# Norm parameters and gate biases added through TensorE, and the order of the gather groups changed, in a hybrid attention and PEER block

**Profile.** The page is one execution under the profiler, slowest core; times in us unless marked ns, Lnnn a source line. Parts: engine busy times, 40 slices in busy tenths (PEclk is TensorE's granted clock), DMA queues, the critical chain, the costliest instruction groups (busy, mean ns, idle before and its releaser), DMA issues.

```text
span 1889.4 us, 15409 instructions
## 1 busy us (share of the span) xinstructions
PE 1365.8 (72%) x4740; PEld 797.2 (42%) x4740; DVE 1358.2 (72%) x3063; ACT 373.6 (20%) x862; POOL 588.4 (31%) x525
## 2 busy tenths in 40 slices
PE   8988757997998863687767674877776565555564
PEld 7855553874664631243346321433454221111111
DVE  0324178778475688868677999778577989888887
ACT  0133011113442112344010111542011120000000
POOL 0000023333322322434332452434333344444441
PEclk9989888998998887798888886888988787777877
DMA  6331669998889977898999899989999898999995
GB/s 241 136 132 56 228 251 421 411 420 334 325 364 418 390 292 299 352 399 324 419 420 418 347 380 383 379 333 414 416 419 411 340 394 350 422 422 422 421 421 247
DMA packets 100226, 659.86 MB, mean 349 GB/s; under 512 B 10544, under 2 KB 11056, under 8 KB 23344
## 3 DMA queue, kind: packets, MB, share of 16 engines
q0 software_dynamic: 73728, 536.90, 69.9%
q1 hardware_dynamic: 26416, 121.98, 16.4%
HBM read 656.74 MB, written 2.10 MB: 349 GB/s over the span
## 4 chain that ended last, share of the span: by engine, by line
PE 39%; DVE 28%; DMA 23%; issue 5%; ACT 2%; POOL 1%; DVEq 0%; POOLq 0%; SPq 0%; ACTq 0%
DMA ring<-in_uv,idx_cur 20%; PE bank L1257 13%; DVE ring L841 11%; PE bank L1288 4%; PE bank L1087 4%; PE bank L1228 4%; PE bank L1214 3%; DVE y_dve L861 3%; PE bank L1096 2%; PE bank L1202 2%; PE bank L1185 2%; PE bank L1138 2%; DMA wbuf<-in_w_chunks 1%; POOL ring L533 1%; PE bank L1167 1%
## 5 line engine op out<-in xcount | busy, mean ns | idle before, releaser
L533 POOL DMA_INDIRECT ring<-in_uv,idx_cur x512 | 583.9, 1140 | 1003.8 <-PE bank L1257 902.0
L841 DVE CUSTOM_DVE_ANT_0 ring<-ring,h_cur 128x1024 f32<-128x1024 f32 x512 | 611.0, 1223 | 149.0 <-DMA ring<-in_uv,idx_cur 144.2
L1257 PE MATMUL bank<-ring,diag 128*128 128x512 f32 x628 | 355.6, 718 | 207.7 <-DVE diag L858 145.2
L1257 PE MATMUL bank<-ring,proj 128*128 128x512 f32 x620 | 359.7, 733 | 198.5 <-DVE proj L858 124.1
L1257 PEld LDWEIGHTS bank<-ring,proj 128*128 128x128 f32 x620 | 136.0, 231 | 404.2 <-DVE proj L858 173.0
L1257 PEld LDWEIGHTS bank<-ring,diag 128*128 128x128 f32 x628 | 135.0, 226 | 406.1 <-DVE diag L858 192.2
L861 DVE SCALAR_TENSOR_TENSOR y_dve<-ring,wts,y_dve 128x1024 f32<-128x1024 f32 x200 | 256.2, 1281 | 1.9
L1030 ACT ACTIVATE gelu<-dots 128x2 f32<-128x2 f32 x256 | 51.5, 203 | 964.1 <-DVE dots L841 963.5
L651 DVE TENSOR_REDUCE negmax<-bank 128x1 f32<-128x512 f32 x64 | 42.8, 688 | 81.9 <-PE bank L1138 81.5
L521 POOL COPY idx_cur<-idx_new 128x64 int32<-128x64 int32 x8 | 4.1, 510 | 268.0 <-DVE idx_new L832 268.0
L850 DVE TENSOR_TENSOR wts<-gelu,gate_cur 128x2 f32<-128x2 f32 x256 | 41.3, 161 | 63.5 <-ACT gelu L1030 61.5
(11 more groups left out here) (156 smaller groups left out, 1362.7 us busy)
## 6 DMA issues: line engine op xcount, KB each, us to landing
wbuf<-in_w_chunks SPq DMA_DIRECT2D x36, 1024.0 KB, 10.1
proj<-in_w_chunks SPq DMA_DIRECT2D x28, 1024.0 KB, 11.4
ring<-in_w_in SPq DMA_DIRECT2D x17, 1024.0 KB, 5.1
wbuf<-in_w_in SPq DMA_DIRECT2D x12, 1024.0 KB, 9.0
ring<-in_uv,idx_cur POOLq DMA_INDIRECT x512, 11.6
wbuf<-in_b_gate SPq DMA_DIRECT2D x4, 1024.0 KB, 7.4
work<-in_w_chunks SPq DMA_DIRECT2D x16, 256.0 KB, 11.2
proj<-in_ln SPq DMA_DIRECT2D x4, 1024.0 KB, 9.3
```

The lines of the kernel that those rows point to most:

```text
L533: nc.gpsimd.indirect_dma_start(out=slot(n), out_offset=None, in_=uv_d, in_offset=bass.IndirectOffsetOnAxis(ap=idx_cur[:, i:i + 1], axis=0) ...
L841: ins = v.tensor_tensor_reduce(out=u, in0=u, in1=h_cur[:], scale=1.0, scalar=0.0, op0=ALU.mult, op1=ALU.add, accum_out=dots[:, n % STAGED: ...
L1257: ins = t_.matmul(bank[j][:], diags[n % STAGED], slot(n)[:, D + j * 512:D + (j + 1) * 512], start=False, stop=False, skip_group_check=True)
```

**Starting point.**

- Device time, median of 3 runs: 1891.07 us (1889.52 to 1892.79)
- Device time of the profiled execution: 1891.61 us
- Span of the profiled execution: 1889.4 us
- TensorE busy: 1365.8 us (72%)
- VectorE busy: 1358.2 us (72%)
- ScalarE busy: 373.6 us (20%)
- GpSimd busy: 588.4 us (31%)
- Moved by DMA: 659.86 MB, mean 349 GB/s
- of it by the 512 gathers: 536.90 MB
- Chain that ended last, by engine: TensorE 39%, VectorE 28%, DMA 23%, issue 5%

**Computes.**

```python
proj = x @ w_in                     # q/k/v of both attentions, 2 x 1024 gate logits
ya = gqa_attention(...)             # 8 query heads, 2 kv heads, rms norm, rotary
yb = diff_attention(...)            # 4 heads, two softmaxes each, sub-norm
gates = jax.nn.sigmoid(gate_logits + b_gate).reshape(B, S, 2, D)
merged = gates[:, :, 0, :] * (ya @ w_proj_a) + gates[:, :, 1, :] * (yb @ w_proj_b)
h = layer_norm(DN_ALPHA * x + merged @ w_out, ln1_g, ln1_b)
# PEER: 8 heads, top 16 of 128 x 128 experts for each token
q = (h @ w_query); s = q . sub_keys; sv, si = top_k(s, 16)
cv, ci = top_k(all sums of the two halves, 16); gates = softmax(cv)
u = u_table[experts]; a = sum(h * u); w = gelu(a) * gates
y = sum over the 128 chosen experts of w * v_table[experts]
out = layer_norm(DN_ALPHA * h + y, ln2_g, ln2_b)
```

**Change tried.** Three inputs were loaded as broadcasts to 128 partitions in each block (gate bias, first norm's and second norm's gain and bias, 1 MB each). They are now loaded once, as rows on four partitions, and TensorE spreads them into PSUM as products of a row of ones with them. The gate bias is one more product at the end of each gate tile's accumulation, and the two VectorE additions go. The norm is written as ((x - mean) * gain) * (1/std) + bias in two VectorE operations that read gain and bias from PSUM. h, the indices and the gates have two buffers each, in place of copies at the end of a round and of GpSimd's copy of the indices. `y_dve` begins as ALPHA * h, written by ScalarE, in place of zeros. The list `ORDER` changes: attention and expert choice have one and two groups more, the stages from the branch projections to the queries three less, and VectorE's share in the sums of many groups is another. The stream has 16 pieces in place of 18, with the buffers shifted. The descriptor memory of the gathers is 2048 in place of 4096.

```diff
-GATE_W, BRANCH_W, OUT_W, LN1_W, QUERY_W, N_W = 0, 1, 5, 9, 10, 18
-BUFFER = [0, 1, 2, 0, 1, 3, 2, 0, 1, 3, 2, 0, 1, 3, 2, 0, 1, 3]
+BRANCH_W, OUT_W, QUERY_W, N_W = 0, 4, 8, 16
+BUFFER = [1, 2, 0, 1, 3, 2, 0, 1, 3, 2, 0, 1, 3, 2, 0, 1]
 W_BUFS = 4
-DVE_STEPS = 211
-BEGIN_STEPS = 4
-FIN_STEPS = 8
+DVE_STEPS = 210
+FIN_STEPS = 5
...
-         "late_copy11", "D1", "attend13", "gates", "sigmoid", "S1", "attend14", "subln", "G2", "y_tiles",
-         "y_copy", "G2", "branches", "G2", "merge", "G2", "m_tiles", "m_copy", "outproj", "G2", "G2", "ln1",
-         "G2", "h_tiles", "h_copy", "query0", "G2", "qq_copy0", "keys0", "query1", "G2", "s_copy0", "qq_copy1",
-         "keys1", "top0", "query2", "G2", "s_copy1", "qq_copy2", "keys2", "G2", "top1", "query3", "G2",
-         "s_copy2", "qq_copy3", "keys3", "cand0", "G1", "best0", "s_copy3", "top2", "G1", "chooseA0", "exp0",
-         "G0", "chooseB0", "chooseC0", "G1", "top3", "cand1", "G0", "best1", "G0", "chooseA1", "exp1", "G0",
-         "chooseB1", "chooseC1", "G2"]
-USED = "-xxxxxxxxxxx--x-x-x-x-x-x-x-x-x-"
+         "late_copy11", "D1", "attend13", "sigmoid", "S1", "G1", "attend14", "subln", "G2", "y_tiles", "y_copy",
+         "branches", "G3", "G2", "merge", "m_tiles", "m_copy", "outproj", "ln1_rows", "G3", "ln1", "h_tiles",
+         "h_copy", "query0", "G3", "qq_copy0", "keys0", "query1", "G2", "s_copy0", "qq_copy1", "keys1", "top0",
+         "query2", "G2", "s_copy1", "qq_copy2", "keys2", "G1", "top1", "query3", "G1", "s_copy2", "qq_copy3",
+         "keys3", "G0", "cand0", "G0", "best0", "s_copy3", "top2", "G0", "chooseA0", "exp0", "G1", "chooseB0", "G0",
+         "chooseC0", "top3", "G0", "cand1", "best1", "G0", "chooseA1", "exp1", "G0", "chooseB1", "G0", "chooseC1",
+         "ln2_rows", "G0"]
+USED = "-xxxxxxxxxxx--x-x--xx-x-x-x-x-x-"
...
-        h_new = sb("h_new", [P, D])
-        h_cur = sb("h_cur", [P, D])
+        h = [sb("h0", [P, D]), sb("h1", [P, D])]
         diag = sb("diag", [P, STAGED // 2, P])
         y_dve = sb("y_dve", [P, D])
         ident = sb("ident", [P, P])
-        zeros = sb("zeros", [P, P])
+        ones = sb("ones", [P, P])
+        zeros = sb("zeros", [P, 2])
+        rows = sb("rows", [P, 3, 512])
...
+            for i in range(4):
+                sp.dma_start(rows[32 * i:32 * i + 1, :, :].rearrange("p a c -> p (a c)"), rows_d[i:i + 1, :]
+                             ).then_inc(rows_landed, 16)
...
-                sp.wait_ge(chosen, 2 * b + 2)
-                sp.dma_start(ln2, ln2_d.to_broadcast([P, 2 * D])).then_inc(ln2_landed, 16)
...
-            def take(c, half):
-                cols = slice(half * SLOTS // 2, (half + 1) * SLOTS // 2)
-                pool.wait_ge(chosen, 2 * c + half + 1)
-                pool.sem_inc(waits_passed, 1)
-                nc.gpsimd.tensor_copy(idx_cur[:, cols], idx_new[:, cols]).then_inc(idx_taken, 1)
-                pool.wait_ge(idx_taken, 2 * c + half + 1)
-                pool.sem_inc(waits_passed, 1)
             for c in range(NB):
                 for half in range(2):
-                    take(c, half)
+                    pool.wait_ge(chosen, 2 * c + half + 1)
+                    pool.sem_inc(waits_passed, 1)
...
-                if name == "gates":
-                    if b == 1:
-                        dve.wait_ge(late_tiles_copied, (QG_CH + 2) * LATE)
-                    elif b == 0:
-                        dve.wait_ge(*tile_copied(NCH - 1, 0))
-                    landed(b, GATE_W)
-                    for n in range(2):
-                        g = proj[:, ds(b * COLS + GT + n * D, D)]
-                        v.tensor_tensor(g, g, wbuf[:, 0, n * D:(n + 1) * D], ALU.add).then_inc(gate_logits_ready, 1)
-                elif name == "rope":
+                if name == "rope":
...
-                    root_of(steps, b, 2, mv[:, 1:2], 1, 1.0, LN_EPS)
-                    steps.alone(v.tensor_scalar(h_new[:], h_new[:], mv[:, 0:1], rinv[:, 0:1], ALU.subtract, ALU.mult))
-                    landed(b, LN1_W)
-                    steps.alone(v.tensor_tensor(h_new[:], h_new[:], whole[BUFFER[LN1_W]][:, 0:D], ALU.mult))
-                    v.tensor_tensor(h_new[:], h_new[:], whole[BUFFER[LN1_W]][:, D:2 * D], ALU.add).then_inc(h_ready, 1)
+                    v.tensor_scalar(ss[:, 0:1], mv[:, 1:2], 1.0, LN_EPS, ALU.mult, ALU.add).then_inc(meansq_ready, 1)
+                    dve.wait_ge(ln1_rows_ready, 2 * b + 1)
+                    steps.did(v.scalar_tensor_tensor(hb[:], hb[:], mv[:, 0:1], psum[:, 6 * 512:8 * 512],
+                                                     ALU.subtract, ALU.mult))
+                    dve.wait_ge(roots_ready, 3 * b + 3)
+                    steps.alone(v.reciprocal(rinv[:, 0:1], root[:, 0:1]))
+                    dve.wait_ge(ln1_rows_ready, 2 * b + 2)
+                    v.scalar_tensor_tensor(hb[:], hb[:], rinv[:, 0:1], psum[:, 2 * 512:4 * 512], ALU.mult, ALU.add
+                                           ).then_inc(h_ready, 1)
...
+                if own:
+                    dve.wait_ge(y_begun, B // BATCHES + 1)
...
-            def begin(b):
-                hold["steps"].wait()
-                steps = hold["begin"] = Steps(dve, begin_step, b * BEGIN_STEPS)
-                steps.did(v.memset(y_dve[:], 0.0))
-                steps.did(v.tensor_copy(gate_cur[:, 0:SLOTS // 2], gate_new[:, 0:SLOTS // 2]))
-                steps.alone(v.tensor_copy(h_cur[:], h_new[:]))
-            def begin_rest():
-                hold["steps"].wait()
-                steps = hold["begin"]
-                steps.alone(v.tensor_copy(gate_cur[:, SLOTS // 2:], gate_new[:, SLOTS // 2:]))
-                assert steps.n == BEGIN_STEPS, steps.n
             def add_up(c):
                 steps = Steps(dve, fin_step, c * FIN_STEPS)
                 for n in range((c + 1) * SLOTS - RING, (c + 1) * SLOTS):
                     dve.wait_ge(*freed(n))
+                dve.wait_ge(y_begun, c + 1)
                 for n in range(2):
                     col = slice(n * 512, (n + 1) * 512)
-                    steps.did(v.scalar_tensor_tensor(y_out[:, col], h_cur[:, col], ALPHA, bank[n][:], ALU.mult, ALU.add))
-                steps.wait()
-                v.tensor_tensor(y_out, y_out, y_dve[:], ALU.add).then_inc(y_free, 1)
-                dve.wait_ge(y_free, c + 2)
+                    v.tensor_tensor(y_out[:, col], y_dve[:, col], bank[n][:], ALU.add).then_inc(y_free, 1)
+                dve.wait_ge(y_free, 2 * c + 2)
                 return steps
...
+                dve.wait_ge(ln2_rows_ready, c + 1)
+                steps.did(v.scalar_tensor_tensor(y_out, y_out, fmv[:, 0:1], psum[:, 2 * 512:4 * 512],
+                                                 ALU.subtract, ALU.mult))
                 dve.wait_ge(froot_ready, c + 1)
                 steps.alone(v.reciprocal(froot[:], froot[:]))
-                steps.alone(v.tensor_scalar(y_out, y_out, fmv[:, 0:1], froot[:, 0:1], ALU.subtract, ALU.mult))
-                dve.wait_ge(ln2_landed, 16 * min(c + 1, NB - 1))
-                steps.alone(v.tensor_tensor(y_out, y_out, ln2[:, 0:D], ALU.mult))
-                v.tensor_tensor(y_out, y_out, ln2[:, D:2 * D], ALU.add).then_inc(out_ready, 1)
+                v.scalar_tensor_tensor(y_out, y_out, froot[:, 0:1], psum[:, 4 * 512:6 * 512], ALU.mult, ALU.add
+                                       ).then_inc(out_ready, 1)
                 assert steps.n == FIN_STEPS, steps.n
...
-                steps = add_up(b - 1)
-                begin(b)
-                begin_rest()
-                finish(b - 1, steps)
+                finish(b - 1, add_up(b - 1))
...
+            def begin_y(c):
+                if c > 0:
+                    act.wait_ge(y_free, 2 * c)
+                act.wait_ge(h_ready, c + 1)
+                a.activation(y_dve[:], h[c % 2][:], ACT.Copy, scale=ALPHA).then_inc(y_begun, 1)
...
+            def row(kind, i, c0, width):
+                return ones[32 * i:32 * i + 1, :], rows[32 * i:32 * i + 1, kind, c0:c0 + width]
+            def tile_of(out, x, w, p):
+                gate = p - KV_CH - Q_CH
+                for k in range(KD):
+                    ins = t_.matmul(out, x[:, k, :], w[:, k, :], start=(k == 0), stop=(k == KD - 1 and gate < 0))
+                if gate >= 0:
+                    ins = t_.matmul(out, *row(0, gate // 2, gate % 2 * CW, CW), start=False, stop=True)
+                return ins
...
+                elif name == "ln1_rows":
+                    for i in range(4):
+                        ins = t_.matmul(bank[(6, 7, 2, 3)[i]], *row(1, i, 0, 512), start=True, stop=True)
+                        if i % 2:
+                            ins.then_inc(ln1_rows_ready, 1)
+                elif name == "ln2_rows":
+                    ln2_rows(b - 1)
...
+            def ln2_rows(c):
+                pe.wait_ge(s_ready, 4 * min(c + 2, NB))
+                pe.wait_ge(qqT_ready, 4 * min(c + 2, NB))
+                if c > 0:
```

(108 more changed lines are left out.)

23 lines of the change are left out of this document (7 added, 16 removed), and 6 rows, old and new, of the table FIRST_ORDER.

**Outcome.**

| | before | after |
|---|---|---|
| Device time, median | 1890.3 us (1887.56 to 1892.79, 4 runs) | 1868.78 us (1867.1 to 1870.56, 4 runs) |
| Span of the profiled execution | 1889.4 us | 1868.7 us |
| VectorE busy | 1358.2 us | 1299.6 us |
| TensorE busy | 1365.8 us | 1423.9 us |
| Moved by DMA | 659.86 MB | 648.38 MB |

What follows compares the result with a forecast made beforehand. DMA was taken to bound weight streaming and the last gathers, VectorE expert choice, with attention's DMA share at 0.78. Rounds 45 us, less in the first, plus last norm 3 were taken as 42: 1891 - 42 = 1849 us, range 1822 to 1876.

Steps and rivals of the forecast that it cites:

- TensorE's new work, "a few of rows, mostly where it is not last": On TensorE: some 10 us of added sums and a few of rows, mostly where TensorE is not last.
- 3 MB a round less, 7.5 us: In the DMA queue: 3 MB less each round, 2.5 us per MB at 422 GB/s, so 7.5 us.
- VectorE's work off the round: Each round VectorE loses two gate additions (2.4 us) and about 4 to 5 us of end-of-round copies and norm operations.
- the last norm: After the last gathers: the last norm was to give 3 us.
- Groups out of the full stage: Twelve gathers leave the full stage, 30 us of DMA; dots in attention and choice cost VectorE some 15 us; net gain smaller.
- eight sums a round to TensorE: Each round TensorE takes eight of VectorE's sums, 8 x 1.28 = 10 us, partly paid back by diagonals.
- The rounds together: Three rounds gain 12 to 18 us each, 45 in all, less in the shorter first.
- The rival, slower at 1905 us: Moved groups lengthen VectorE- and TensorE-bound stages 10 us a round more than freed, weight landing holds streaming; slower: chance 0.06.

**Why the prediction was half right.**

**Measured outcome and its main causes.** The kernel went from 1890.3 to 1868.8 us, 1.1% faster, where 1849 us was forecast. Two things pull against each other. The changed kernel without its 32 gate bias products took 1848.9 us, 2.1% below the kernel before: the new group list, VectorE's shorter work and the rest of the change are worth some 40 us. The products take about 20 of them back, since most stand where TensorE alone is the critical path.

**The step that failed: TensorE's new work, "a few of rows, mostly where it is not last".** The forecast priced the rows at a few microseconds and looked for them in the rounds. But 20 of the 32 gate products run before round 1: eight in block 0's gate tiles, and twelve in the loop between block 0 and round 1, where TensorE projects pieces of `w_in` for blocks 1 to 3 without a gap and the chain of waits has only TensorE in it. Round 1 opened at 440.7 us with the products, at 423.5 without them and at 424.6 in the kernel before. The price was off as well. A product on one row lengthens a tile in the loop by 0.8 us (three tiles take 12.63 us and not 10.36), nearly twice the 0.43 us that it costs over 128 rows. The other twelve stand in round 1's attention: that round took 313.4 us with them and 305.1 without. What they replaced, two VectorE additions, took 2.4 us a block. No run keeps these additions in the changed kernel, so the net price of the exchange is not measured.

**Why one row is dearer than 128.** The weight loads of the changed kernel in that loop show it (start us, us, instruction, idle before):

```profile
406.11 0.29 PEld L1072 LDWEIGHTS psum<-rows,ones 1*128 1x128 f32 x2 [0.33 <-issue]
406.73 3.32 PEld L1070 LDWEIGHTS psum<-wbuf,proj 128*128 128x128 f32 x16 [0.33 <-issue]
```

The first weight load of the one-row product starts only after 0.33 us of idle, and so does that of the next full product; the loads of the 32 products waited 10.6 us in all. With the same products over 128 rows (a repeated column of the identity as weights, and the bias rows with zeros in the other partitions) they waited 1.7 us, and the kernel took 1859.5 us, ratio 0.983 where the changed kernel had 0.989. Nor is the wait a matter of a single row. In the kernel before, the attention's products on 64 rows have it too, behind a full one in block 0:

```profile
117.62 3.32 PEld L1096 LDWEIGHTS bank<-ring 128*128 128x128 f32 x16
121.27 0.29 PEld L1138 LDWEIGHTS bank<-kT,work 64*128 64x128 f32 x2 [0.33 <-issue]
122.33 0.42 PEld L1155 LDWEIGHTS bank<-ident,work 128*128 128x128 f32 x4 [0.76 <-issue]
```

The Trainium skill, "TensorEngine Tiling (Array Packing)", section Key Properties, says: "Changing tiling mode (not just tile) drains the TensorE". The traces agree with it, if products on one row and on 64 rows count as other modes, which they can't show: the wait stands on both sides of such a product and goes when it has 128 rows. The Trainium skill, "TensorE: Matmul & The Clock Gate", section Why this matters for your kernels, gives a single product on 32 rows the time of one on 128; here, among full products, one on a single row cost 0.6 to 0.8 us where one on 128 rows cost 0.43, and the measurement decides.

**3 MB a round less, 7.5 us: wrong.** The forecast multiplied bytes by the full rate. With the same three loads cut to an eighth and nothing else changed, the kernel took 1886.8 us and not 1888.9, 0.15% less, and full rounds stayed at 406 us. The gate bias was loaded at the start of a round (issued at 750.6 and 1155.1 us, with a DMA share of 0.87 and 1.01 in the 7 us from 750 and from 1155). The first norm's load stood in the stage from the sub-norm to the first norm, where the DMA is full (share 1.01), and the second norm's at the round's end (1.02), and even there nothing was won: the full stage kept its length within 1 us, at 410 GB/s. Gathers took the freed bandwidth: in 82 us of that stage they moved 24.42 MB where it was 23.45, and the loads 9.18 where it was 10.33. The rate was then lower in expert choice (377 GB/s where it was 393). That these gathers, landed earlier, only waited longer for their turn fits this, but no run shows it.

**VectorE's work off the round: right in kind.** It was forecast as some 7 us a round. Without the gate additions and the gains and biases of both norms (7.3 us a block) the kernel before took 1872.0 us, 17 us less, of which 2 to 5 us came in each round. So a microsecond of VectorE's work was worth 0.7 us in round 1 and 0.3 to 0.45 in the full rounds. The end of a round, from adding up to the next dot, went from 10.3 to 5.7 us in the change. From the last norm 3 us were forecast; with the store it gave 1.2 (8.6 to 7.4 us).

**Groups out of the full stage: right in kind.** The forecast was 30 us less DMA there for twelve gathers, and a net gain well below that, since attention and choice take them. The new list alone gave the kernel before 0.68% (13 us), and its absence cost the changed kernel 0.74%. Between sub-norm and first norm eight gathers less took off 21 to 23 us a round, at 2.5 us each (the other four left the stage of the query weights, which did not get shorter); attention gave back 9 to 13 and the query stage 5 to 7. The forecast read room for transfers in attention from 40 us with a DMA share of 0.78; over the whole stage it was 0.89, and one group more there is 10 us of gathers. What stayed was 3 to 9 us a full round. The list also hands eight sums a round to TensorE, which no run parts from the moved groups. The forecast gave them 10 us on either engine; in a full round of the kernel before with the new list TensorE was busy for 15 to 18 us more and VectorE for 13 less.

**The rounds together: right in part by luck.** Forecast were 12 to 18 us for each of three. Full rounds gained 14.7 and 15.3 us, and round 1, with the gate products, 4.7, without them 13.0. But in the two full rounds the list alone gave 7.4 us, the VectorE operations alone 5.4 and the bytes alone 0.9, 13.7 of 30.0. The changed kernel with the old list had gained 16.3 there, so some 6 us come only with the list and the rest together; the others lie in what no run takes alone: the copies at the round's end, GpSimd's index copy, the start of `y_dve` on ScalarE, the descriptor memory. TensorE's granted clock rose from 0.85 and 0.84 to 0.87 in these rounds, and no run holds it fixed; with the list alone it was 0.85 and 0.86. That the kernel without gate products met the forecast of 1849 us is chance, since the bytes, a term of its sum, gave next to nothing. The sum was loose, too: 45 us from the rounds and 3 from the last norm were taken as 42, with no size given for what round 1 gains less.

**The rival, slower at 1905 us, did not come.** Attention, the query stage and expert choice did lengthen with the new list, but by 14 to 20 us together and not by more than the 21 to 23 that it freed. Its price did not follow either: 10 us a round more than freed, in three rounds, would be about 1920 us.

**What to carry to other kernels.**

Before moving work to another engine, look at every place where it will stand, not only at the round that repeats: a cheap operation is dearest in the stretch where its engine has no gap. Bytes are worth their time only in a stage that waits for them; cut the load and keep the instructions to see it. A bias added by a one-row product in a stream of full float32 products is cheaper padded to 128 rows (0.43 us and not 0.82 a tile here).

**What the runs showed of the hardware.**

A float32 product of one row with 256 columns, between products of 128 rows, cost 0.62 us up to the next instruction, with 0.33 us of idle time before its weight load, and 0.8 us per tile in the loop; over 128 rows it cost 0.43 us. The same 0.33 us stood before the weight load of a 64-row product behind a full one. A stretch at a DMA share of 1.01 and 410 GB/s did not shorten when 1 MB of loads was taken out of it, since gathers moved 1 MB more: a full DMA was no proof that each of its bytes was on the path.
